# Order of work at the seams between the stages of a two-block network in split precision

**Profile.** How to read it: one execution, slowest core, us unless ns; L and a number is a source line. 1 busy time by engine, 2 the same in 40 slices (tenths; PEclk the granted TensorE clock), 3 DMA queues, 4 the chain that set the end, 5 groups by cost and what they waited for, 6 DMA issues and landing times.

```text
span 3200.8 us, 60699 instructions
## 1 busy us (share of the span) xinstructions
PE 3160.3 (99%) x26086; PEld 3125.2 (98%) x26086; DVE 1862.8 (58%) x2026; ACT 1602.6 (50%) x2075; POOL 0.2 (0%) x4
## 2 busy tenths in 40 slices
PE   7999999999999999999999999999999999999999
PEld 7899999999999999999999999999999999999999
DVE  5655555545554577765554555556667665666664
ACT  6654443333433366754443344446556655646663
POOL 0000000000000000000000000000000000000000
PEclk9999999999999999999999999999999999999999
DMA  6335555645556555555565455655656545655644
GB/s 219 105 110 166 176 176 171 197 158 171 177 177 199 156 172 177 166 186 191 187 206 189 162 190 185 207 161 154 178 158 176 169 157 173 176 165 165 178 151 139
DMA packets 525217, 550.00 MB, mean 172 GB/s; under 512 B 10640, under 2 KB 518800, under 8 KB 523920
## 3 DMA queue, kind: packets, MB, share of 16 engines
q1 hardware_dynamic: 525072, 547.88, 54.9%
HBM read 541.56 MB, written 2.10 MB: 170 GB/s over the span
## 4 chain that ended last, share of the span: by engine, by line
PE 96%; ACT 2%; DVE 2%; issue 0%; DMA 0%; DVEq 0%; ACTq 0%
PE ps L591 88%; PE ps L660 2%; PE ps L917 1%; PE ps L908 1%; PE ps L727 0%; PE ps L925 0%; PE ps L834 0%; PE ps L755 0%; PE ps L889 0%; DVE w_lo L1494 0%; PE ps L732 0%; PE ps L884 0%; PE ps L918 0%; ACT w_hi L1020 0%; ACT s L1407 0%
## 5 line engine op out<-in xcount | busy, mean ns | idle before, releaser
L591 PE MATMUL ps<-x_hi,w_hi 128*128 128x256 f32 (+1 forms) x6032 | 1707.9, 283 | 24.6 <-DVE w_lo L1621 10.2
L591 PE MATMUL ps<-x_lo,w_hi 128*128 128x256 f32 (+1 forms) x6032 | 1706.3, 283 | 0.0
L591 PE MATMUL ps<-x_hi,w_lo 128*128 128x256 f32 (+1 forms) x6032 | 1701.4, 282 | 0.0
L591 PEld LDWEIGHTS ps<-x_hi,w_hi 128*128 128x128 f32 x6032 | 1137.4, 189 | 33.5 <-issue 21.4
L591 PEld LDWEIGHTS ps<-x_lo,w_hi 128*128 128x128 f32 x6032 | 1135.3, 188 | 0.7
L591 PEld LDWEIGHTS ps<-x_hi,w_lo 128*128 128x128 f32 x6032 | 1135.7, 188 | 0.0
L1498 DVE TENSOR_TENSOR w_lo<-raw,w_hi 128x1024 fp32r<-128x1024 f32 (+3 forms) x496 | 651.1, 1314 | 586.9 <-ACT w_hi L1020 586.5
L1020 ACT ACTIVATE w_hi<-raw 128x1024 fp32r<-128x1024 f32 (+3 forms) x496 | 560.0, 1131 | 733.9 <-PE ps L591 717.5
L1494 DVE TENSOR_TENSOR w_lo<-raw,w_hi 128x1024 fp32r<-128x1024 f32 (+2 forms) x496 | 595.4, 1202 | 511.5 <-ACT w_hi L1015 507.1
L1015 ACT ACTIVATE w_hi<-raw 128x1024 fp32r<-128x1024 f32 (+2 forms) x496 | 513.5, 1037 | 409.1 <-PE ps L591 406.1
L591 PE MATMUL ps<-hid_hi,w_lo 128*128 128x272 f32 (+1 forms) x1408 | 401.0, 285 | 0.0
(11 more groups left out here) (277 smaller groups left out, 2081.6 us busy)
## 6 DMA issues: line engine op xcount, KB each, us to landing
raw<-ffn_w_gu_dram SPq DMA_DIRECT2D x176, 1024.0 KB, 5.1
raw<-w_in_dram SPq DMA_DIRECT2D x128, 1024.0 KB, 5.4
raw<-ffn_w_down_dram SPq DMA_DIRECT2D x64, 1408.0 KB, 6.4
raw<-w_out_dram SPq DMA_DIRECT2D x32, 1024.0 KB, 5.3
raw<-lru_w_in_dram SPq DMA_DIRECT2D x24, 1024.0 KB, 5.5
raw<-mla_w_o_dram SPq DMA_DIRECT2D x16, 1024.0 KB, 5.2
raw<-lru_w_o_dram SPq DMA_DIRECT2D x16, 1024.0 KB, 5.2
raw<-lru_y_gates_dram SPq DMA_DIRECT2D x8, 1280.0 KB, 5.6
```

Of the source, the lines that this page charges most:

```text
L591: mm = pe.matmul(out, l, r, start=first and k == 0 and i == 0, stop=last and k == kn - 1 and i == 2)
```

**Starting point.**

| what | value |
| --- | --- |
| time, median of three runs | 3203.99 us |
| profiled execution: its own time | 3202.56 us |
| its span in the trace | 3200.8 us |
| TensorE matmuls busy | 3160.3 us (99%) |
| VectorE busy | 1862.8 us (58%) |
| ScalarE busy | 1602.6 us (50%) |
| DMA | 550.00 MB, mean 172 GB/s |

**Task.**

```python
def mla_mixer(h, w_in, q_norm, kv_norm, w_uq, w_ukv, w_o):
    proj = h @ w_in
    c_q, c_kv, k_rope = jnp.split(proj, [Q_LORA, Q_LORA + KV_LORA], axis=-1)   # 512, 512, 64
    c_q = rms_norm(c_q, q_norm)
    c_kv = rms_norm(c_kv, kv_norm)
    q = (c_q @ w_uq).reshape(B, T, MLA_HEADS, QK_NOPE + QK_ROPE)
    kv = (c_kv @ w_ukv).reshape(B, T, MLA_HEADS, QK_NOPE + V_HEAD)
    k_rope = apply_rope(k_rope, cos, sin)
    ...
    return out @ w_o

def rglru_mixer(h, w_in, conv_w, conv_b, w_ga, b_ga, w_gx, b_gx, lam, w_o):
    xb, yb = jnp.split(h @ w_in, 2, axis=-1)
    yb = jax.nn.gelu(yb, approximate=True)
    ...
    _, hs = lax.associative_scan(combine, (a, b), axis=1)
    return (hs.astype(h.dtype) * yb) @ w_o

def second_block(x, norm_gain, w_in, q_norm_gain, k_norm_gain, forget_bias, w_out):
    for layer in range(DEPTH):                                                 # 2
        h = rms_norm_2(x, norm_gain[layer])
        proj = jnp.einsum('bsd,dc->bsc', h, w_in[layer].astype(jnp.float32))
        ...
        y = jnp.stack([o_a, o_b, o_c, o_d], axis=1)
        y = y.transpose(0, 3, 1, 2, 4).reshape(bsz, seq, MIX_WIDTH)
        y = y * jax.nn.silu(gate)
        x = x + jnp.einsum('bsc,cd->bsd', y, w_out[layer].astype(jnp.float32)).astype(x.dtype)
    return x
```

**Patch.** The latents' reciprocal root and norm are taken between the weight splits of slots 6 to 8, the second sum of squares stands in the middle of slot 8, and the matmul that turns the rotary key follows the first query product. The wait for the attention's turned values stands behind the first output slot. Half of the recurrence's gate functions go ahead of the first output slots. At the first turn of an attention layer the second sum of squares comes one slot later, and the token factors come behind one more weight split. The first four result chunks of an attention layer are split during its last unit into `head_hl`, the next four right behind that unit's slots, and in the first turn of the output product the second contraction half is done in the order: column pair 0 chunks 8 to 13, pair 1 chunks 8 to 13, pair 0 chunks 14 and 15, pair 1 chunks 14 and 15; the last unit's probabilities and values stand between them.

```diff
@@ -582,12 +584,12 @@
                         at_chunk(k0 + k)
+                    x_of = (a_hi[:, k0 + k, :], a_lo[:, k0 + k, :])
+                    if ahead is not None and k0 + k < 4:
+                        x_of = (ahead[:, 0, k, :], ahead[:, 1, k, :])
                     for out, c in outs:
-                        for i, (w, a) in enumerate(((hi, a_hi), (hi, a_lo), (lo, a_hi))):
-                            if moving_weights:
-                                l, r = a[:, k0 + k, c], w[:, k, :]
-                            else:
-                                l, r = w[:, k, c], a[:, k0 + k, :]
+                        for i, (w, x) in enumerate(((hi, x_of[0]), (hi, x_of[1]), (lo, x_of[0]))):
+                            l, r = (x[:, c], w[:, k, :]) if moving_weights else (w[:, k, c], x)
                             mm = pe.matmul(out, l, r, start=first and k == 0 and i == 0,
...
@@ -641,13 +643,11 @@
             pe.wait_ge(pair_free[0], 2)
-            use_slot(8, 0, KD, P, 0, xh, xl, [(bank(0), slice(0, P))], True, True)
-            sum_squares(N_KV, 2, T, 5)
-
-            pe.wait_ge(tables_in, 16)
-            pe.wait_ge(pads_made, 4)
-            pe.wait_ge(pair_free[0], 3)
-            pe.matmul(bank(6), swap, kr_raw[:], start=True, stop=True).then_inc(kr_rot, 1)
+
+            def latent_squares(k):
+                if k == KD // 2:
+                    sum_squares(N_KV, 2, T, 5)
+            use_slot(8, 0, KD, P, 0, xh, xl, [(bank(0), slice(0, P))], True, True, at_chunk=latent_squares)
...
@@ -684,6 +684,9 @@
                 if begins:
+                    pe.wait_ge(tables_in, 16)
+                    pe.wait_ge(pads_made, 4)
+                    pe.matmul(bank(6), swap, kr_raw[:], start=True, stop=True).then_inc(kr_rot, 1)
                     pe.wait_ge(x_ready, N_KV.hi0 + NC_LORA)
...
@@ -800,8 +803,7 @@
             pe.wait_ge(mo_ready, HEADS - 1)
-            pe.wait_ge(vv_out, PAIRS)
-            turns(WO, 4, 8, xh, xl, T, last_pair, {1: turn_last})
+            turns(WO, 4, 8, xh, xl, T, last_pair, {0: lambda: pe.wait_ge(vv_out, PAIRS), 1: turn_last})
...
@@ -936,15 +938,14 @@
                 rl = LT * layer
-                def layer_squares():
-                    sum_squares(N_LAYER[layer], 8, SEQ, 4)
-                    if layer == 0:
-                        sum_squares(N_GAINED, 8, SEQ, 5, acc_gained)
+                layer_sums = {1: lambda: sum_squares(N_LAYER[layer], 8, SEQ, 4)}
+                if layer == 0:
+                    layer_sums[2] = lambda: sum_squares(N_GAINED, 8, SEQ, 5, acc_gained)
...
                     turn(place, rl, rl, 8, xh2, xl2, SEQ, normed(N_LAYER[layer]) if u == 0 else None,
-                         {1: layer_squares} if u == 0 else None)
+                         layer_sums if u == 0 else None)
                     if u == 0:
...
@@ -994,15 +995,45 @@
-                def last_unit(k):
-
-                    if k == KD - 6:
-                        turn_probs2(UNITS - 1)
-                    if k == KD - 3:
-                        values2(UNITS - 1)
+                out_place = after(B2, 2 * UNITS)
+
+                def result_split(k):
                     if k % 2 == 0:
-                        pe.wait_ge(sp_ready, 8 + k // 2 + 1 + 8 * layer)
-                turns(after(B2, 2 * UNITS), 4, 8, xh2, xl2, SEQ, last_unit, add=rl)
+                        if k < 4:
+                            pe.wait_ge(ahead_ready, 2 * layer + k // 2 + 1)
+                        else:
+                            pe.wait_ge(sp_ready, 8 + 6 * layer + k // 2 - 1)
+
+                def late_half(x, chunks):
+
+                    n = out_place.n + 2 + x
+                    hi, lo = slot_view(w_hi, n % 2, 8, 256), slot_view(w_lo, n % 2, 8, 256)
+                    for k in chunks:
+                        if k in (8, 12):
+                            pe.wait_ge((lo_half, lo_made)[k // 12], n + 1 + 4 * rl)
+                        if x == 1 and k == 11:
+                            values2(UNITS - 1)
+                        if x == 0:
+                            result_split(k)
+                        for m in range(2):
+                            for i, (w, a) in enumerate(((hi, xh2), (hi, xl2), (lo, xh2))):
+                                mm = pe.matmul(bank(2 * x + m, SEQ), w[:, k - 8, P * m:P * m + P], a[:, k, :], start=False,
+                                               stop=k == KD - 1 and i == 2)
+                        if k == 11:
+                            mm.then_inc(slot_half, 1)
+                    return mm
+                for x in range(2):
+                    pair_wait(x, out_place.p[x] + rl)
+                    use_slot(out_place.n + x, rl, 8, 256, 0, xh2, xl2,
+                             [(bank(2 * x + m, SEQ), slice(P * m, P * m + P)) for m in range(2)], True, False,
+                             at_chunk=result_split if x == 0 else None, ahead=head_hl)
+                late_half(0, range(8, 14))
+                turn_probs2(UNITS - 1)
+                late_half(1, range(8, 14))
+                late_half(0, (14, 15)).then_inc(slot_done, 1)
+                late_half(1, (14, 15)).then_inc(slot_done, 1)
+                with pe.Fori(1, 4) as r:
+                    turn(out_place, r + rl, r + rl, 8, xh2, xl2, SEQ, ahead=head_hl)
...
@@ -1039,6 +1070,10 @@
+            def split_ahead(src, to):
+                for b in range(2):
+                    act.activation(to[:, 0, 2 * b:2 * b + 2, :], src[:, 2 * b:2 * b + 2, :], ACT.Copy).then_inc(ahead_hi, 1)
+
             def split(src, blocks, tokens):
...
@@ -1047,16 +1082,16 @@
-            def turn(place, rn, width, read_out, tail, before_last=None, behind_last=None):
+            def turn(place, rn, width, read_out, tail, before_last=None, behind_tail=None):
...
                 hi(place.n + 3, rn, width)
-                if behind_last:
-                    behind_last()
                 if tail:
                     hi(place.n + 4, rn, tail)
+                if behind_tail:
+                    behind_tail()
                 read_out(0)
...
@@ -1128,20 +1170,13 @@
                     hi(6, 0, W8)
+                    latent_rsqrt(N_Q)
                     hi(7, 0, W8)
+                    upper(N_Q, NC_LORA, c_hi[:, 0:NC_LORA, :], T)
                     hi(8, 0, KD * P)
...
                     latents(1)
-            def latent_rsqrt(nm):
-
-                act.wait_ge(eps_added, nm.n0)
-                act.activation(rstd[:], mean_eps[:], ACT.Ln).then_inc(ln_made, 1)
-                act.wait_ge(ln_made, nm.n0 + 1)
-                act.activation(rstd[:], rstd[:], ACT.Exp, scale=-0.5).then_inc(rstd_made, 1)
-
-            latent_rsqrt(N_Q)
-            upper(N_Q, NC_LORA, c_hi[:, 0:NC_LORA, :], T)
-            hi(HEAD.n, 0, 4 * UQ)
+                    hi(HEAD.n, 0, 4 * UQ)
             latent_rsqrt(N_KV)
...
@@ -1331,6 +1366,7 @@
                 if before_tail:
+                    gate_functions(r, (0, 1))
                     act.wait_ge(slot_done, LRU.n + 8 + 4 * rn)
...
@@ -1349,7 +1385,6 @@
             hi(LWO.n + 2, 0, W8)
-            gate_functions(3, (0, 1))
             gate_functions(3, (2, 3))
...
@@ -1456,14 +1491,21 @@
                             c.then_inc(pair_free[0], 1)
+                            if u == UNITS - 1:
+                                act.wait_ge(slot_done, n + 8 + 4 * rl)
+                                split(yT, (2, 3), SEQ)
                         else:
...
-                    turn(after(B2, 2 * u + 1), rl, W8, values_gates, W8, before_last=head_rsqrt)
+                    def behind_norm():
+                        head_rsqrt()
+                        if u == UNITS - 1:
+                            split_ahead(yT, head_hl)
+                    turn(after(B2, 2 * u + 1), rl, W8, values_gates, W8, before_last=behind_norm)
                 out_place = after(B2, 2 * UNITS)
-                split(yT, range(7), SEQ)
+                split(yT, (4, 5, 6), SEQ)
                 hi(out_place.n + 2, rl, W8)
...
@@ -1633,9 +1681,9 @@
             lo(3, 0, W8)
+            lo(4, 0, W8)
             clear(N_Q)
             dve.tensor_scalar(eps_r[:], ps[:, 6, 0:T], EPS / D, EPS * EPS, ALU.mult, ALU.add).then_inc(eps_r_made, 1)
-            lo(4, 0, W8)
             accumulate(N_Q, 0, T)
...
@@ -1649,23 +1697,23 @@
             lo(7, 0, W8)
+            norm(N_Q, cr[:, 0:NC_LORA, :], NC_LORA, lambda c: vc("q_norm", c),
+                 c_hi[:, 0:NC_LORA, :], c_lo[:, 0:NC_LORA, :], T)
             lo(8, 0, KD * P)
...
                 accumulate(N_KV, x, T)
-            norm(N_Q, cr[:, 0:NC_LORA, :], NC_LORA, lambda c: vc("q_norm", c),
-                 c_hi[:, 0:NC_LORA, :], c_lo[:, 0:NC_LORA, :], T)
+            latent_mean(N_KV, 5)
             lo(HEAD.n, 0, 4 * UQ)
...
             dve.tensor_tensor(kr_raw[:], ps[:, 0, 0:T], rmix[:], ALU.mult).then_inc(pair_free[0], 1)
-            latent_mean(N_KV, 5)
```

(38 more changed lines are left out.)

**Forecast.** TensorE was taken to bound the kernel, with only idle time at the seams to win: 3.5 + 3 + 3 + 3 + 0.5 = 13 us, so 3204 becomes 3191 us, with a range of 3183 to 3199.

**Outcome.** About level: a run takes 0.3% less time than it did.

The changed kernel takes 3193.18 us, the median of seven runs (3191.99 to 3193.91), against 3203.65 us before in the same comparison (3201.37 to 3205.66). The ratio is 0.997 with a 95% interval of 0.996 to 0.9979. The forecast of 3191 us with 3183 to 3199 held it.

What follows compares the result with a forecast made beforehand.

Steps and rivals of the forecast that it cites:

- latent seam: Behind the latents: 3.5 us won of 5.9 idle, the first query product standing in for the 4.2 us rotary key wait.
- last product turns: The two last product turns: 3.1 us of 3.5 idle won in each, 1.6 given back, 3 us for the two.
- recurrent seam: Recurrent layer's output product: half of ScalarE's gate functions leave the chain that ended late, 3 us won of 5.0 idle.
- only its idle time can be won: Whole kernel: TensorE is busy 3160.3 of 3200.8 us, its matmuls stay, so only idle time at the seams can go.
- the earlier split of the fifth slot: Ahead of the first heads: one weight split taken earlier wins half a microsecond.
- expected short waits for weights at slots 7 and 8: Latents: root and norm go ahead of weight splits, so short waits for weight halves come in at these slots.
- layer start: First attention layer: the second sum of squares moves one weight slot later, longer than its 3.3 us wait; 3 us won.
- give-back: Last product turns: the next turn comes to banks VectorE has not yet read, an estimated 1.6 us goes back.
- strongest way to the other side: Norms hold slots 7 and 8 some 4 us each, last turns give back more than they win: 3212 us; slower 0.04.

**Why the time fell by 10 us and not by 13.**

The main cause of the gain is the latent seam's new order on VectorE and ScalarE: root and norm of the first latents are done while TensorE still works on slots 6 to 8, so the second latents' root, norm and the weight split behind it end earlier. That split starts at 76.7 us instead of 82.8. With this part alone on the old kernel the time fell from 3202.57 to 3196.04 us: 6.5 us, against 10.5 for the whole change. The rest came from the last product turns, 3.1 us in the traces, and the recurrent seam, 1.9; the first attention layer's start lost 2.2 again.

Point by point, as the prediction had it:

- TensorE bounds, the matmuls stay, and only its idle time can be won: right for the whole, as busy time moved by 0.8 us and the span by 9.2. At a single seam it is not: the 99 matmuls behind the latents took 13.8 us instead of 15.6, since the granted clock there was 1.00 and not 0.92.
- The latents win 3.5 us and the earlier split of the fifth slot 0.5, since the key's wait of 4.2 us goes: too small, and its reason was off. 6.4 us were won. The fifth slot's earlier split won 0.8 us at 39 us, and the wait at slot 8 had taken it back by 65 us. TensorE's waits from 38 to 104 us fell from 9.2 to 4.1 us, and with them went 3.4 us at half clock (granted clock 0.50 instead of 1.00), which the sum had left out. Moving the key's matmul, which I named first, is worth nothing: moved alone on the old kernel it gave 3203.16 against 3202.57 us, and with it put back the changed kernel still gained 10.0 us, against 10.5. The expected short waits for weights at slots 7 and 8 came as one of 0.5 us at slot 8, for banks that ScalarE had not yet read; that the second latent norm still ends late was right, with 0.9 us.
- The recurrent seam wins 3 us of 5.0, as half of ScalarE's gate functions leave the chain that ends late: this step failed too. Set against a lead of 6.4 us at this seam's start, the chain's scan on VectorE began only 0.3 us earlier (1337.01 us against 1343.76, the lines below). Six gate functions, 2.5 us, had left the chain. But moving them ahead of the first result chunks held those chunks up by 0.8 us, so that TensorE waited 2.2 us instead of 1.5 at the product's entry, and the sigmoids behind them had to load their table again, 1.3 us; they began 2.1 us later. In the changed kernel with only the second sum of squares put back, whose code here is the same, the half clock fell behind the later wait for weights, as in the kernel before: its waits were 4.6 us against 4.9, and the seam won 0.4. In the changed kernel's own profiled execution the half clock fell behind the entry, the later waits were 1.1 us and not 2.4, and the seam won 1.9. So some 1.5 us of the 1.9 hang on where the half clock fell, which no run controlled. This part was not tried alone.
- The layer start wins 3 us, the wait of 3.3 for the sum of squares: this is the step that failed most. 2.2 us were lost in the profiled execution. The wait belonged to no one sum: VectorE did a chain of squares and, right behind it, the weight split that the next slot needs. With the sum moved away TensorE waited 5.2 us for that split instead of 3.3 and 0.7, and the sum's matmuls, which had been done within the wait, came on top. With that sum alone put back, the changed kernel gained 12.0 us over the old one instead of 10.5, and the seam in its trace was 2.1 us shorter. Against the changed kernel with only the key's matmul put back, which has the same wait of 5.2 us, it was 0.9 us shorter. The other 1.2 us are the half clock, which lasted 6.8 us in the changed kernel's trace and 3.4 in those two.
- The last turns win 3.1 us each and give 1.6 back: right, and the give-back came as worked out. 3.5 us of idle time went and 1.7 came back in each, and the traces differ by 1.6 us at the first and 1.5 at the second. The traces alone show it; this part was not tried alone.
- The strongest way to the other side, norms that hold slots 7 and 8 for 4 us each, did not come: the one wait there was 0.5 us.

The range held because the misses partly cancelled, and that is luck: in the traces the latents gave 2.4 us more than forecast, the layer start and the recurrent seam 6.3 less.

How the give-back looks in the kernel after: VectorE splits the next slot's second half (the fence's first line) and only then reads the banks, and TensorE's first matmul of the next turn waits for that (the second fence). VectorE and then TensorE, start, us, instruction:

```profile
2605.78 1.23 DVE L1540 TENSOR_TENSOR w_lo<-raw,w_hi 128x1024 fp32r<-128x1024 f32 x1 [1.19 <-ACT w_hi L1051]
2606.92 0.69 DVE L1611 TENSOR_TENSOR h<-ps,h 128x512 f32<-128x512 f32 x1
```

```profile
2607.74 0.50 PE L593 MATMUL ps<-head_hl,w_hi 128*128 128x256 f32 x2 [1.68 <-DVE h L1611]
```

The recurrent seam in the kernel before, the first of the second group of sigmoids on ScalarE and the scan on VectorE:

```profile
1325.83 0.46 ACT L1311 ACTIVATE lr<-ps,vec 128x272 f32<-128x272 f32 x1
1343.76 2.57 DVE L1822 TENSOR_TENSOR_SCAN xc<-la,lb 128x272 f32<-128x272 f32 x4
```

In the kernel after, the gate functions moved ahead, then the sigmoids' table loaded again, and the scan:

```profile
1310.80 0.50 ACT L1346 ACTIVATE li<-ps,vec 128x272 f32<-128x272 f32 x1
1311.32 1.28 ACT L1320 ACT_TABLE_LOAD   x1
1312.62 0.52 ACT L1320 ACTIVATE la<-lr,lvec 128x272 f32<-128x272 f32 x1
...
1320.23 1.28 ACT L1346 ACT_TABLE_LOAD   x1
1321.53 0.49 ACT L1346 ACTIVATE lr<-ps,vec 128x272 f32<-128x272 f32 x1
...
1337.01 2.57 DVE L1870 TENSOR_TENSOR_SCAN xc<-la,lb 128x272 f32<-128x272 f32 x4
```

Each load takes 1.28 us, and the function behind it starts 1.3 us after the load does, with the load starting as soon as the function ahead has ended. The Trainium skill, page "ScalarE: Activation LUTs", section "What ACT_TABLE_LOAD costs", has some 1283 ns for the load and some 1380 ns more for a drain, 2.66 us in all; the load agrees here, and no such drain stands between these lines, so 1.3 us is the price in this kernel.

**What to carry to other kernels.**

Before a wait's length is booked as gain, look at what the engine that ended it does next: if the next thing TensorE needs stands right behind it in that engine's program order, moving the waiting matmul only moves the wait. Here it brought nothing for a wait of 4.2 us, and moving the chain brought 6.5. Matmuls that are done inside a wait that stays cost nothing; moving them out cost their time, 0.9 us here. Work taken out of a late chain counts only by what the chain's end moves: 2.5 us of gate functions moved it by 0.3. Where two accumulations are interleaved so as to end together, the next turn waits for the bank read-out, 1.7 us here; giving the read-out a place ahead of the next weight split was not tried.

**What the runs showed of the hardware.**

The clock came into these sums beside the waits. In every profiled execution TensorE's granted clock fell from 1.00 to 0.50 (2.4 to 1.2 GHz) behind some of the waits (the shortest 2.1 us, the longest 5.2) and came back after 3.4 us, or 6.8 once; at the first attention layer's start 16 matmuls were done in 3.4 us at half clock, and right behind them 29 in 3.3 us at the full one, so one such stretch costs about 1.5 us. It cost less where TensorE would have waited soon after anyway, as at the recurrent seam. The Trainium skill, page "TensorE: Matmul & The Clock Gate", Part 1, has the same two levels, and tells of them as the throttled state and its release by activity; the trace agrees with the levels.

Which wait is followed by it is not fixed by the wait's length. The wait of 2.2 us at the recurrent entry was followed by the half clock in the changed kernel, and in the kernel with the second sum of squares put back the same wait was not: there the clock fell behind a later wait of 2.1 us. TensorE from 1316 to 1320 us and from 1342 to 1346 us, in the changed kernel:

```profile
1316.00:1320.00 4.00, 3.41 (x18) 0.65 0.00 0
1342.00:1346.00 4.00, 4.00 (x34) 1.00 0.41 104
```

With the second sum of squares put back:

```profile
1316.00:1320.00 4.00, 3.58 (x30) 1.00 0.00 0
1342.00:1346.00 4.00, 4.00 (x25) 0.66 0.43 117
```

What decides it was not tried, and stays open. The same part of that page of the Trainium skill has it that the clock's watch runs on by itself and does not start anew with a kernel, so that the point where the clock changes varies from run to run; the shift is what these lines show, the reason for it no run here does. For a seam that is worth one to two microseconds a single profiled execution can therefore be off by some 1.5 us either way (0.4 against 1.9 us at the recurrent seam, with the same code).
